# The last five gate pairs of a gated encoder block as seven products of 256-column blocks

**Profile.** The page is one execution under the profiler, slowest core; times in us unless marked ns, Lnnn a source line. Parts: engine busy times, 40 slices in busy tenths (PEclk is TensorE's granted clock), DMA queues, the critical chain, the costliest instruction groups (busy, mean ns, idle before and its releaser), DMA issues.

```text
span 341.6 us, 4244 instructions; the slowest of 8 cores (339.3 to 341.6 us)
## 1 busy us (share of the span) xinstructions
PE 331.5 (97%) x1606; PEld 275.6 (81%) x1606; DVE 207.1 (61%) x352; ACT 163.0 (48%) x297; POOL 46.6 (14%) x46
## 2 busy tenths in 40 slices
PE   5999999999999999999999999999999999999992
PEld 2888878889898988988788888888888888887882
DVE  1798289667898989996845535262626262713445
ACT  4796296335877978875713232322323131312222
POOL 2003100000206247263600000000000000000010
PEclk9899999999999999999999999999999999999998
DMA  7975124130110032213069632423231313200113
GB/s 160 318 239 149 61 65 145 47 123 9 61 63 8 4 123 63 69 61 125 0 183 317 211 123 72 135 70 122 64 123 61 125 61 124 96 28 0 53 72 123
DMA packets 12116, 34.66 MB, mean 101 GB/s; under 512 B 1600, under 2 KB 3264, under 8 KB 12096
## 3 DMA queue, kind: packets, MB, share of 16 engines
q1 hardware_dynamic: 11808, 34.19, 30.8%
q10 hardware_dynamic: 288, 0.20, 0.2%
HBM read 32.29 MB, written 2.10 MB: 101 GB/s over the span
## 4 chain that ended last, share of the span: by engine, by line
PE 92%; issue 3%; DMA 2%; DVE 1%; ACT 1%; POOLq 0%; POOL 0%; SPq 0%; ACTq 0%
PE bank L1121 25%; PE bank L1123 25%; PE bank L1122 25%; PE bank L1154 4%; PE bank L1243 3%; PE bank L1156 2%; PE bank L1228 2%; DMA arena_f<-in_x_t 2%; PE bank L1230 2%; PE bank L1256 2%; PE bank L1255 2%; DVE w_lo L754 0%; ACT w_hi L504 0%; ACT h_hi L509 0%; DVE arena_f L1004 0%
## 5 line engine op out<-in xcount | busy, mean ns | idle before, releaser
L1121 PE MATMUL bank<-h_hi,w_hi 128*128 128x512 f32 (+1 forms) x288 | 107.8, 374 | 0.1
L1123 PE MATMUL bank<-h_hi,w_lo 128*128 128x512 f32 (+1 forms) x288 | 106.7, 371 | 0.0
L1122 PE MATMUL bank<-h_lo,w_hi 128*128 128x512 f32 (+1 forms) x288 | 106.7, 371 | 0.0
L754 DVE TENSOR_TENSOR w_lo<-raw,w_hi 128x1024 fp32r<-128x1024 f32 (+1 forms) x51 | 62.5, 1233 | 20.8 <-ACT w_hi L504 20.8
L1121 PEld LDWEIGHTS bank<-h_hi,w_hi 128*128 128x128 f32 x288 | 54.3, 189 | 9.9 <-DVE w_lo L754 0.8
L1123 PEld LDWEIGHTS bank<-h_hi,w_lo 128*128 128x128 f32 x288 | 54.3, 189 | 9.8
L1122 PEld LDWEIGHTS bank<-h_lo,w_hi 128*128 128x128 f32 x288 | 54.3, 189 | 9.0
L504 ACT ACTIVATE w_hi<-raw 128x1024 fp32r<-128x1024 f32 (+1 forms) x51 | 50.1, 989 | 19.0 <-PE bank L1123 15.6
L867 DVE TENSOR_TENSOR arena_f<-bank,rstd_row 128x512 f32<-128x512 f32 x26 | 17.8, 686 | 31.4 <-PE bank L1123 31.4
L620 ACT ACTIVATE arena_f<-arena_f 128x512 f32<-128x512 f32 x16 | 10.1, 631 | 45.9 <-DVE arena_f L867 45.9
L984 DVE SCALAR_TENSOR_TENSOR arena_f<-arena_f,bank 128x512 f32<-128x512 f32 x16 | 10.3, 684 | 30.0 <-PE bank L1123 30.0
(11 more groups left out here) (139 smaller groups left out, 506.7 us busy)
## 6 DMA issues: line engine op xcount, KB each, us to landing
raw<-in_w_in SPq DMA_DIRECT2D x31, 512.0 KB, 3.7
raw<-in_w_ab SPq DMA_DIRECT2D x8, 512.0 KB, 3.5
raw<-in_w_out SPq DMA_DIRECT2D x8, 512.0 KB, 3.3
arena_f<-in_x_t SPq DMA_DIRECT2D x8, 384.0 KB, 9.1
arena_f<-in_x SPq DMA_DIRECT2D x4, 512.0 KB, 8.1
out<-arena_f SPq DMA_DIRECT2D x6, 256.0 KB, 2.1
raw<-in_w_in SPq DMA_DIRECT2D x8, 128.0 KB, 8.1
raw<-in_w_in SPq DMA_DIRECT2D x2, 256.0 KB, 9.1
```

The lines of the kernel that those rows point to most:

```text
L754: nc.vector.tensor_tensor(w_lo[:, w % SPLITS, 0:n], raw[:, w % RAWS, 0:n], w_hi[:, w % SPLITS, 0:n].bitcast(F32), ALU.subtract).then_inc(s ...
L1121: nc.tensor.matmul(dst, a[0], b[0], start=start, stop=False)
L1122: nc.tensor.matmul(dst, a[0], b[1], start=False, stop=False)
L1123: return nc.tensor.matmul(dst, a[1], b[0], start=False, stop=stop)
```

**Old kernel.**

| | before |
|---|---|
| median of 3 runs | 344.15 us (343.88 to 346.02) |
| profiled execution, its own time | 343.74 us |
| its span, slowest core (core 4) | 341.6 us; the eight cores 339.3 to 341.6 us |
| granted TensorE clock, mean | 0.992 on core 4, 0.992 to 0.998 over the cores |
| busy: TensorE, its weight load | 331.5 us (97%), 275.6 us (81%) |
| busy: VectorE, ScalarE, GpSimd | 207.1 us (61%), 163.0 us (48%), 46.6 us (14%) |
| DMA | 34.66 MB |

**Reference program.**

```python
def reference(x, norm_g, w_in, attn_sink, pool_w, pool_scale, w_branch_a, w_branch_b, w_out, final_norm_g):
    ...
        h = rms_norm(x, norm_g[l])                       # x (1, 4096, 1024), float32
        proj = jnp.einsum('bsd,de->bse', h, w_in[l])
        q, k, v, z_a, u_b, z_b, g_a, g_b = jnp.split(proj, offsets, axis=-1)
        attn = windowed_gqa(q, k, v, attn_sink[l]) * jax.nn.silu(z_a)
        y_a = jnp.einsum('bsc,cd->bsd', attn, w_branch_a[l])
        pool = multiscale_pool(u_b, pool_w[l], pool_scale[l]) * jax.nn.silu(z_b)
        y_b = jnp.einsum('bsc,cd->bsd', pool, w_branch_b[l])
        merged = jax.nn.sigmoid(g_a) * y_a + jax.nn.sigmoid(g_b) * y_b
        x = x + jnp.einsum('bsd,de->bse', merged, w_out[l])
    return rms_norm(x, final_norm_g)
```

**Modification.** The gate pairs j = 3 to 7 are computed as 2 x 2 blocks: the inputs in two halves of 512, the tokens in two halves of 256, and the pair's two tiles `ga` and `gb`. Of the eight block products (12 matmuls of 256 columns each, with the three passes) seven are left, on sums and differences of blocks. Four weight sums `S1` to `S4` are made by VectorE for each pair, and four sums of token blocks once. The nine operands of a pair (seven for the products, two halves of `ab`) are split in pieces of 512 columns and take a ring of eight such slots in the split buffers. The results are assembled in three PSUM banks and by copies and additions into the gate buffer. For the token sums the core's own tokens are fetched a second time, in four pieces, scaled by the norm gain on ScalarE, and combined in place. The residual rows are fetched from `ga` 5 on, and the final gain at the fourth output tile. The output projection is unchanged apart from the slots of its weights and the waits ahead of its banks.

```diff
+FOLD = 3
+NF = KD - FOLD
+OPERANDS = ("A11", "S1", "A12", "S2", "a", "S4", "S3", "b", "A22")
+NO = len(OPERANDS)
...
 AHEAD = 3
 RAWS = 4
 
...
+def operand_number(j, kind):
+    return NO * (j - FOLD) + OPERANDS.index(kind)
+def operand_slot(n):
+    return (2 * (PLAIN % SPLITS) + n) % (2 * SPLITS)
...
 
 HEAD_BANKS = (6, 7, 4, 5, 1, 6, 7, 4, 5, 7)
...
-RESIDUAL_AT = [INDEX[("ga", 2)] + 2 * m for m in range(NB)]
+TOKENS_AT = (INDEX[("gb", 2)], INDEX[("gb", 2)], INDEX[("ab", 2)], INDEX[("ga", 3)])
+RESIDUAL_AT = [INDEX[("ga", 5)] + 2 * m for m in range(NB)]
 
 
...
+        xs = arena_f[:, 2 * D:6 * D].rearrange("p (k t) -> p k t", k=KD)
+        t1, t3 = xs[:, 0:4, 0:QT], xs[:, 0:4, QT:T]
+        t4, t2 = xs[:, 4:8, 0:QT], xs[:, 4:8, QT:T]
...
+        s1, s3, s2, s4 = [u_flat[:, i * T:(i + 1) * T] for i in range(4)]
+        ops_hi = w_hi[:, :, :].rearrange("p s (h c) -> p (s h) c", h=2)
+        ops_lo = w_lo[:, :, :].rearrange("p s (h c) -> p (s h) c", h=2)
...
         mix_bank, pv_bank, t_bank = bank[1], bank[2], bank[3:6]
+        y_bank, z_bank = bank[5], bank[6]
+        def x_bank(j):
+            return bank[7 if j % 2 else 4]
...
             def load_weight(w):
-                if w >= RAWS:
+                if w >= RAWS and folded(TILES[w - RAWS]):
+                    kind, j = TILES[w - RAWS]
+                    last = {"ga": "A12", "gb": "A22", "ab": "b"}[kind]
+                    sp.wait_ge(op_lo, operand_number(j, last) + 1)
+                    sp.wait_ge(sum_made, 4 * (j - FOLD + 1))
+                elif w >= RAWS:
 
                     sp.wait_ge(split_lo, split_count(w - RAWS))
                 sp.dma_start(raw[:, w % RAWS, 0:cols_of(TILES[w][0])], source(w))\
...
             def load_final_gain():
-                sp.wait_ge(pooled_l, NG)
+                sp.wait_ge(op_lo, ALL_OPERANDS)
                 sp.dma_start(g_final[:, :], final_g.to_broadcast([P, D])).then_inc(final_in, 16)
 
...
+                for i in range(4):
+                    if w != TOKENS_AT[i]:
+                        continue
+                    if i == 0:
+                        sp.wait_ge(pt_done, 3 * UNITS)
+                    if i == 1:
+                        sp.wait_ge(prod_done, NB)
+                    if i == 3:
+                        sp.wait_ge(po_lo_done, NG)
+                    sp.dma_start(xs[:, 2 * i:2 * i + 2, :],
+                                 x_t[2 * i:2 * i + 2, :, OWN].rearrange("k p t -> p k t"))\
+                      .then_inc(tokens_in[i], 16)
                 if w == RESIDUAL_AT[0]:
 
-                    sp.wait_ge(pt_done, 3 * UNITS)
-                    sp.wait_ge(prod_done, NB)
-                    sp.wait_ge(po_lo_done, NG)
+                    sp.wait_ge(t_lo_done, 4)
                 if w in RESIDUAL_AT:
                     m = RESIDUAL_AT.index(w)
                     sp.dma_start(y[:, m, :], x[m * P:(m + 1) * P, :]).then_inc(res_in[m], 16)
...
+            def operand_hi(j, kind):
+                n = operand_number(j, kind)
+                if kind[0] == "S":
+                    act.wait_ge(sum_made, 4 * (j - FOLD) + {"S1": 1, "S3": 2, "S2": 3, "S4": 4}[kind])
+                else:
+                    w = INDEX[({"A": "ga", "a": "ab", "b": "ab"}[kind[0]] if kind != "A22" else "gb", j)]
+                    act.wait_ge(raw_in[w % RAWS], raw_count(w))
+                if n < 2 * SPLITS:
+                    act.wait_ge(tile_done, PLAIN - SPLITS + 1 + n // 2)
+                else:
+                    act.wait_ge(op_used, n - 2 * SPLITS + 1)
+                nc.scalar.activation(operand(n)[0], operand_source(j, kind), ACT.Copy).then_inc(op_hi, 1)
+            def copy_product(j, a, half):
+                at = NO * (j - FOLD)
+                src, used = {(0, 0): (x_bank(j), 1), (1, 1): (z_bank, 2), (0, 1): (x_bank(j), 4)}[(a, half)]
+                act.wait_ge(op_used, at + used)
+                act.wait_ge(merged_l, j - 1)
+                nc.scalar.activation(gate[:, j % 2, a, half * QT:(half + 1) * QT], src[:, 0:QT],
+                                     ACT.Copy).then_inc(copied, 1)
+            def folded_tanh(j, a):
+                act.wait_ge(gate_full, 2 * (j - FOLD) + a + 1)
+                if a:
+                    act.wait_ge(win_read, 4 * (j - FOLD) + 4)
+                g = gate[:, j % 2, a, :]
+                nc.scalar.activation(g, g, ACT.Tanh, scale=0.5).then_inc(gate_done, 1)
+            def scale_tokens(k):
+                act.wait_ge(tokens_in[k // 2], 16)
+                nc.scalar.activation(xs[:, k, :], xs[:, k, :], ACT.Copy,
+                                     scale=g_col[:, k:k + 1]).then_inc(tokens_done, 1)
+            def t_hi(i):
+                act.wait_ge(t_made, {1: 1, 3: 2, 2: 3, 4: 4}[i])
+                if i == 3:
+                    for half in range(2):
+                        ins = nc.scalar.activation(t3_hi_room(half), t3[:, 2 * half:2 * half + 2, :], ACT.Copy)
+                else:
+                    if i == 4:
+                        act.wait_ge(tile_done, INDEX[("gb", FOLD - 1)] + 1)
+                    src, hi, lo = t_parts(i)
+                    ins = nc.scalar.activation(hi, src, ACT.Copy)
+                ins.then_inc(t_hi_done, 1)
+            def folded_step(j):
+                if j == FOLD:
+                    operand_hi(j, "S3")
+                operand_hi(j, "b")
+                copy_product(j, 0, 0)
+                operand_hi(j, "A22")
+                if j > FOLD:
+                    folded_tanh(j - 1, 0)
+                    folded_tanh(j - 1, 1)
+                if j == KD - 1:
+                    copy_product(j, 1, 1)
+                    merge_hi(j - 1)
+                    copy_product(j, 0, 1)
+                    split(INDEX[("out", 0)])
+                    split(INDEX[("out", 1)])
+                    folded_tanh(j, 0)
+                    split(INDEX[("out", 2)])
+                    folded_tanh(j, 1)
+                    split(INDEX[("out", 3)])
+                    merge_hi(j)
+                    return
+                operand_hi(j + 1, "A11")
+                copy_product(j, 1, 1)
+                operand_hi(j + 1, "S1")
+                merge_hi(j - 1)
+                copy_product(j, 0, 1)
+                operand_hi(j + 1, "A12")
+                operand_hi(j + 1, "S2")
+                operand_hi(j + 1, "a")
+                operand_hi(j + 1, "S4")
+                operand_hi(j + 1, "S3")
 
...
+            for t in GATE_TILES[2:GATE_TILES.index(("gb", FOLD - 2))]:
                 finish([t], True)
-            for i in range(len(OUT_TILES) - AHEAD):
-                split(INDEX[("out", i)] + AHEAD)
+            finish([("gb", FOLD - 2)], True)
+            for k in range(KD):
+                scale_tokens(k)
+            finish([("ab", FOLD - 2)], True)
+            t_hi(1)
+            operand_hi(FOLD, "A11")
+            operand_hi(FOLD, "S1")
+            gate_tanh(("ga", FOLD - 1))
+            t_hi(3)
+            t_hi(2)
+            operand_hi(FOLD, "A12")
+            operand_hi(FOLD, "S2")
+            gate_tanh(("gb", FOLD - 1))
+            t_hi(4)
+            operand_hi(FOLD, "a")
+            operand_hi(FOLD, "S4")
+            for j in range(FOLD, KD):
+                folded_step(j)
+            for i in range(SPLITS, len(OUT_TILES)):
+                split(INDEX[("out", i)])
 
             for n, (m, at, to) in enumerate(PIECES):
                 act.wait_ge(y_done, n + 1)
...
+            def operand_lo(j, kind):
+                n = operand_number(j, kind)
+                dve.wait_ge(op_hi, n + 1)
+                hi, lo = operand(n)
+                nc.vector.tensor_tensor(lo, operand_source(j, kind), hi.bitcast(F32),
+                                        ALU.subtract).then_inc(op_lo, 1)
+            def weight_sums(j):
+                for kind in ("ga", "gb"):
+                    w = INDEX[(kind, j)]
+                    dve.wait_ge(raw_in[w % RAWS], raw_count(w))
+                a11, a12 = operand_source(j, "A11"), operand_source(j, "A12")
+                a22 = operand_source(j, "A22")
+                a21 = raw[:, INDEX[("gb", j)] % RAWS, 0:T]
+                done = 4 * (j - FOLD)
+                if j > FOLD:
+                    dve.wait_ge(op_lo, operand_number(j - 1, "S3") + 1)
+                nc.vector.tensor_tensor(s1, a21, a22, ALU.add).then_inc(sum_made, 1)
+                nc.vector.tensor_tensor(s3, a11, a21, ALU.subtract).then_inc(sum_made, 1)
+                dve.wait_ge(sum_made, done + 1)
+                nc.vector.tensor_tensor(s2, s1, a11, ALU.subtract).then_inc(sum_made, 1)
+                dve.wait_ge(sum_made, done + 3)
+                nc.vector.tensor_tensor(s4, a12, s2, ALU.subtract).then_inc(sum_made, 1)
+            def t_make(i):
+                if i == 1:
+                    dve.wait_ge(tokens_done, KD)
+                    nc.vector.tensor_tensor(t1, t3, t1, ALU.subtract).then_inc(t_made, 1)
+                if i == 3:
```

(271 more changed lines are left out.)

8 lines of the change are left out of this document (6 added, 2 removed).

**Forecast.** The prediction took TensorE's matmul stream to bound the kernel where the change acts. From 344.15 us it took 6.1 us for five gate pairs and added 0.7 us for waits, giving 338.8 us, range 337.2 to 342.2.

**Effect.** New time over old: 0.9885, so faster.

The changed kernel takes 340.17 us (median of 4 runs, 339.61 to 340.68). Against the kernel before on the same chips the ratio is 0.9885 (95% interval 0.9857 to 0.9912), so the gain is 1.15%, about 4.0 us. The spans of the cores fell alike: from 339.3 to 341.6 us down to 335.4 to 337.4 us. The times of kernels are medians over fast executions; slow ones, in which the cores of one die run some per cent longer at a lower granted clock, are left out.

A forecast was written before the change was run, and what follows sets the result against it.

The forecast's parts named there:

- TensorE bounds the gate pairs: In the gate pairs TensorE is busy the whole stretch, so time follows the matmul stream if the other engines keep up.
- A pair's products go from 11.16 to 9.94 us, 6.1 us for five: Gate pairs: 84 half-width matmuls at 0.1183 us replace 48 whole ones at 0.2325, saving 1.22 us a pair.
- VectorE goes to about 14 us of a 15.5 us step, and TensorE rarely waits: Gate pairs with branches: VectorE rises from under half to nine tenths busy, but operands come several microseconds ahead of their products.
- 0.7 us allowed for waits at the entry and at the turn to the output projection: Token sums must fit beside the third pair; 0.7 us is added for waits there and at the output projection.
- ScalarE's 5 us of scaling: At the entry, token sums need about 5 us of ScalarE scaling, then four sums and their splits.
- The strongest way to the other side: VectorE's waits stretch a step to 18 us; five take 90 instead of 83.7, kernel near 350.5; slower by over 1%: 0.08.

**Why the prediction was right, and its allowance too small.**

The forecast was 338.8 us, faster by over 1%, and 340.17 us was measured. Ratio to before: 0.9885 (0.9857 to 0.9912).

The main cause of the outcome is one block product less on TensorE in each of five gate pairs, 12 half-width matmuls each. When the eighth product was put back and nothing else changed, the kernel took 345.95 us, 5.8 us more, and was slower than the kernel before (ratio 1.0054, 1.0032 to 1.0077). The output projection behind the pairs took 51.3 us both before and after, and the stretch ahead of them changed by 0.2 us.

Point by point:

- TensorE bounds the gate pairs. Right, but for the first of them. In settled pairs it was busy 35.00 of 35 us after the change as well, and when the eighth product was put back only the first pair hid it, behind a wait that it already had.
- A pair's products go from 11.16 to 9.94 us, 6.1 us for five. Right. The slowest core's five pairs took 79.77 us with 2.06 us of gaps, so 77.71 without, against 83.65 before: 5.94 us. Half-width matmuls cost 0.1185 us where whole ones cost 0.2330. The extra weight loads were hidden, and because two halves cost about 4 ns more than a whole, an eighth of the columns gave not 12.5% but 10.6% of the time of the gate products (5 x 11.16 us).
- VectorE goes to about 14 us of a 15.5 us step, and TensorE rarely waits. Right for settled pairs: 30.48 of 35 us busy, 13.5 us a step, and each of the pairs 4 to 7 took 15.5 to 15.6 us on every core.
- 0.7 us allowed for waits at the entry and at the turn to the output projection. This term was mis-sized. It was 2.06 us, all in the first folded pair; at the turn there was no wait. That is 1.4 us more than was allowed, and the time came out 1.4 us above the forecast. The entry was priced by ScalarE's 5 us of scaling, and VectorE's share was named but not added up. In the triple ahead of the folded pairs VectorE gains four token sums and three of their low parts at 1.22 us each and the fourth low part at 1.29, and the first four weight sums at 0.68: about 12.6 us, part of it running on into the first folded pair. VectorE was busy 15.71 of 16.48 us there, against 7.40 of 16.47 us before the change, and worked almost without pause from 189.9 to about 223 us. So the merge of the pair ahead (j = 2) ended at 217.2 us, ScalarE wrote its high part and then made a copy that TensorE had been waiting for since 216.4.
- The strongest way to the other side was VectorE as the bound of every step, through waits in its fixed order. In settled steps it did not happen. In the first step VectorE's late work did hold TensorE up, 2 us once.

That VectorE's backlog is to blame, and not the order on ScalarE alone, is shown by two runs. With ScalarE's copy moved ahead of the merge, the copy's wait was gone and one of 1.85 us stood at the pair's last product instead, named VectorE. With 2.4 us of low-part work left out of the entry and the order untouched, the five pairs took 77.92 us instead of 79.83 and the kernel 338.30 us. VectorE's own order has a part in it, though. With ScalarE's copy moved and VectorE's reads out of PSUM moved forward too, and no work left out, the gaps of the first pair fell from 2.06 to 0.3 us on every core and the kernel took 339.28 us; a later wait came up in the second pair on three of the eight cores, where a weight tile was fetched later. So the backlog hurts because reads that TensorE needs stand behind work that it needs later. Whether a better order gets the rest back was not tried.

**What to carry to other kernels.**

When a change trades TensorE columns for elementwise work, price two things apart: the settled step and the step at which the scheme starts. An engine at 87% in the settled step has no room to absorb 12 us of set-up, and the debt shows up one stage later, at a wait that names another engine. Before moving the operation that a wait names, see whether the engine behind it has been busy without a pause; if so, reordering the queue of the engine that is named may only move the wait, as here from 1.88 us between two starts to 2.20 to 2.29 us at a later place. Here less work on the loaded engine, or an earlier place in its own queue for what TensorE needs, took most of the wait away.

Halving the width of matmuls costs little while the weight loads stay hidden: here about 4 ns for two halves against a whole, 1.7%. It is enough, though, that the five pairs with eight half-width products took 85.58 us, 1.9 us more than with the same columns in whole width.

**What the runs showed of the hardware that was not expected.**

Behind a single gap in the matmul stream TensorE could fall to its lower clock. Between the starts around it, the gap was 1.88 to 1.98 us in the changed kernel; the granted clock stayed at 1.00 on all eight cores, and they took 79.8 to 80.0 us for the five pairs. With the copy moved, that gap was gone and a later one of 2.20 to 2.29 us stood in its place, and on three of the eight cores the granted clock then read 0.50 (1.2 GHz) for about 3.3 us, with half-width matmuls 0.214 us apart. Their five pairs took 81.4 us, those of the other cores 79.8 to 80.0 us, core 1 among them with its gap of 2.29 us, the longest of the eight, so the length of the gap alone does not tell which core falls. This is 1.5 us for a reordering that changed no amount of work, and it is the likely reason why that kernel took 341.47 us and not 340.2. The Trainium skill, in "TensorE: Matmul & The Clock Gate" (in the part on the HAM clock gate), states that the engine is throttled by default and that "activity releases the throttle"; the rows agree, in that the clock fell only behind the gap and came back under steady matmuls.

The same stands near the start of another trace, that of the kernel with less VectorE work at the entry. On its slowest core TensorE sat idle for 2.94 us ahead of a matmul at 14.74 us, and the granted clock was down behind that; on core 1 it sat idle for 1.83 us at the same place, and the clock stayed up:

```profile
14.50:17.70 3.20, 2.96 (x9) 2.57 (x10) 2.52 (x3) 3.20 (x7) 0.00 (x0) 0.50 1.02 333
```

That core reached the gate pairs last, at 209.02 us, and this execution took 340.36 us where the other three took 337.93 to 338.59 us.
